# The sample's 32 FFN columns join the second 512 tokens as two tiles of 272, and reciprocal roots become one power on GpSimd

## The diff under test

In the four FFN stages that carry the sample, the 32 sample columns lie behind the second block of 512, and the 544 columns are worked as two blocks of 272. The residual is laid out so that they lie side by side too. Mixers and norms keep blocks of 512, 512 and 32. The sample's attention projection has a stage of its own, and the sample's last FFN goes with the first half of the prompt. In every reciprocal root, 11 VectorE operations are replaced by one power with exponent -0.5 on GpSimd.

```diff
@@ -393,8 +393,8 @@
 
     S = Sched(nc)
     A = nc.alloc_sbuf_tensor
-    xT = [A("xT0", [128, 2, 8, 512], F32), A("xT1", [128, 2, 8, 512], F32)]
-    xS = A("xS", [128, 8, 32], F32)
+    xA = [A("xA0", [128, 8, 512], F32), A("xA1", [128, 8, 512], F32)]
+    xB = [A("xB0", [128, 8, 544], F32), A("xB1", [128, 8, 512], F32)]
     hT = A("hT", [128, 8, 1056], BF16)
     act = A("act", [128, KA, 1056], BF16)
     wF = A("wF", [128, NWF, 2048], BF16)
@@ -504,16 +504,20 @@
         return v[:, 0:kt * ncol].rearrange("p (kt c) -> p kt c", kt=kt)
 
     def xv(p, c0, n):
-        return xT[p][:, c0 // 512, :, :] if c0 < 1024 else xS[:, :, 0:n]
+        return xA[p][:, :, :] if c0 == 0 else xB[p if c0 < 784 else 0][:, :, c0 - 512:c0 - 512 + n]
 
     def xk(p, c0, fc=None):
-        p = p if c0 < 1024 else 2
-        return [K("x", p, c0, f) for f in (range(8) if fc is None else fc)]
+        ks = {784: ((p, 512), (2, 1024)), 1024: ((2, 1024),)}.get(c0, ((p, c0),))
+        return [K("x", a, b, f) for (a, b) in ks for f in (range(8) if fc is None else fc)]
+
+    def hk_(c0, kt):
+        return [K("hT", z, kt) for z in ((512, 1024) if c0 == 784 else (c0,))]
 
     dma(PL, CB[:, 0:128], cbd[:, 0:128], [], [K("C0")], "cb", 128 * 128 * 4)
     S.op(DVE, lambda e: e.memset(CB[:, 128:256], 1.0), [], [K("C1")], dur=0.2)
     S.op(DVE, lambda e: e.memset(act[:, 0, 0:512], 0.0), [], [K("act", 0, 0)], dur=0.3)
     dma(SP, G[:], gains[:, :], [], [K("G")], "g", 32768)
+    S.op(PL, lambda e: e.memset(Gx[:, 6:7], -0.5), [], [K("half")], dur=0.2)
     v_ts(Gx[:, 0:4], G[:, 56:60], -1.0, None, MUL, None, [K("G")], [K("Gx")])
     v_ts(Gx[:, 4:6], G[:, 60:62], 0.5, None, MUL, None, [K("G")], [K("Gx")])
     identb = CB[:, B_ID:B_ID + 128]
@@ -521,11 +525,11 @@
 
     def load_x(p, c0, n, pieces, after=()):
         if n == 32:
-            dma(SP, xS[:, :, :], xs[:, :, :], list(after), xk(p, c0), "xs", 131072)
+            dma(SP, xB[0][:, :, 512:544], xs[:, :, :], list(after), xk(p, c0), "xs", 131072)
             return
         w = 8 // pieces
         for z in range(pieces):
-            dma(SP, xT[p][:, c0 // 512, z * w:z * w + w, :], xp[p * 2 + c0 // 512, :, z * w:z * w + w, :], list(after), xk(p, c0, range(z * w, z * w + w)),
+            dma(SP, (xB if c0 else xA)[p][:, z * w:z * w + w, 0:512], xp[p * 2 + c0 // 512, :, z * w:z * w + w, :], list(after), xk(p, c0, range(z * w, z * w + w)),
                 f"x{p}_{c0}_{z}", 262144 * w)
 
     def rsqrt_small(ps_in, bkey, rows, ncol, scale, keep=None):
@@ -538,12 +542,7 @@
         m, y, a, i0 = t
         hi, lo = smb[0:rows, j, 0:ncol], smb[0:rows, j, 8:8 + ncol]
         v_ts(m, ps_in, scale, EPS, MUL, ADD, [K("ps", bkey)], [k])
-        v_ts(i0.bitcast(I32), m.bitcast(I32), 1, None, ALU.logical_shift_right, None, [], [k])
-        v_ts(y.bitcast(I32), i0.bitcast(I32), -1.0, float(MAGIC), MUL, ADD, [], [k])
-        for _ in range(3):
-            v_tt(a, y, y, MUL, [], [k])
-            v_stt(a, a, -0.5, m, MUL, MUL, [], [k])
-            v_stt(y, a, 1.5, y, ADD, MUL, [], [k])
+        S.op(PL, lambda e: e.tensor_tensor(out=y, in0=m, in1=Gx[0:rows, 6:7].to_broadcast([rows, ncol]), op=ALU.pow), [K("half")], [k], dur=0.4)
         if keep is not None:
             hi, lo = smk[0:rows, keep, 0:ncol], smk[0:rows, keep, 8:8 + ncol]
             v_copy(hi, y, [k], [K("smk", keep)])
@@ -606,11 +605,11 @@
         def tile(jj, w_, c0, n, banks=None):
             wv, wk = w_
             v = w8(wv, 8, 256)
-            hk = [K("hT", c0, z) for z in range(8)]
+            hk = [k_ for z in range(8) for k_ in hk_(c0, z)]
             if banks:
                 bg, bu = banks
                 pg, pu = PSV(bg)[:, 0:n], PSV(bu)[:, 0:n]
-            elif n == 512:
+            elif n > 32:
                 bg, bu = bank("f"), bank("f")
                 pg, pu = PSV(bg)[:, 0:n], PSV(bu)[:, 0:n]
             else:
@@ -635,7 +634,7 @@
                         ins = e.matmul(R(PSV(b_)[:, 0:n]), lhsT=w8(w_[0], 8, 256)[:, kt, q * 128:q * 128 + 128],
                                        rhs=hT[:, kt, c0:c0 + n], start=(kt == 0), stop=(kt == 7), skip_group_check=True)
                     return ins
-                S.op(PE, fn, [pieces[kt // 2], K("hT", c0, kt)], [K("ps", b_) for b_ in bs_], dur=mmt(n, 2))
+                S.op(PE, fn, [pieces[kt // 2]] + hk_(c0, kt), [K("ps", b_) for b_ in bs_], dur=mmt(n, 2))
             return bs_
         rank = S.rank
 
@@ -644,7 +643,8 @@
             for (c0, n) in which:
                 norm(p, c0, n, gcol, hT[:, :, c0:c0 + n], K("hT", c0), sqF, "sqF", bank("m" if lead and c0 else "n"), after, kept=(l == 1 and f == 0), lead=bool(lead))
             S.rank = rank
-        norms((subs[2:] + subs[0:2]) if lead else subs)
+        three = len(subs) == 3
+        norms([(1024, 32), (0, 512), (512, 512)] if lead else ([(0, 512), (1024, 32), (512, 512)] if three else subs))
         for part, (j0, nj, wout) in enumerate(((0, KA, wfo0), (KA, KB_, wfo1))):
             first = 0
             if part == 0 and lead:
@@ -654,9 +654,8 @@
                 for z in range(4):
                     dma(PL, wF[:, 0, z * 512:z * 512 + 512], wfi[li, 0][:, z * 512:z * 512 + 512], xk(0, 512, [5]), [pk[z]], f"wfp{z}", 262144)
                 w_ = (wF[:, 0, :], K("wf", 0))
-                for (c0, n) in subs[0:2]:
+                for (c0, n) in subs:
                     tile(0, w_, c0, n, by_feature(w_, pk, c0, n))
-                tile(0, w_, *subs[2])
             elif part == 0:
                 first = NWF
                 ws = [load_w("wf", wfi[li, j], 2048) for j in range(first)]
@@ -680,8 +679,10 @@
                 v_stt(xv(p, c0, n)[:, m, :], PSV(b)[:, 0:n], 0.25, xv(p, c0, n)[:, m, :], MUL, ADD,
                       [K("ps", b)], xk(p, c0, [m]))
                 if last and part == 1:
-                    dst = y_p[:, m, p * 1024 + c0:p * 1024 + c0 + n] if c0 < 1024 else y_s[:, m, :]
-                    dma(SP, dst, xv(p, c0, n)[:, m, :], xk(p, c0, [m]), [], f"y{m % 4}_{c0}_{p}", 512 * n)
+                    np_ = min(n, 1024 - c0)
+                    dma(SP, y_p[:, m, p * 1024 + c0:p * 1024 + c0 + np_], xv(p, c0, n)[:, m, 0:np_], xk(p, c0, [m]), [], f"y{m % 4}_{c0}_{p}", 512 * np_)
+                    if np_ < n:
+                        dma(SP, y_s[:, m, :], xv(p, c0, n)[:, m, np_:n], xk(p, 1024, [m]), [], f"ys{m % 4}", 16384)
             tail = NWF if part == 1 and not last else 0
             for m in range(8 - tail):
                 w_ = load_w("wf", wout[li, m], nj * 128)
@@ -689,8 +690,10 @@
                     out_tile(m, w_, c0, n)
             if tail:
                 ws = [load_w("wf", wout[li, m], nj * 128) for m in range(8 - tail, 8)]
-                for (c0, n) in subs[0:1] + subs[2:] + subs[1:2]:
-                    for q in range(tail):
+                for q in range(tail):
+                    out_tile(8 - tail + q, ws[q], *subs[0])
+                for q in range(tail):
+                    for (c0, n) in subs[1:]:
                         out_tile(8 - tail + q, ws[q], c0, n)
 
     def gla(p, groups, Sst, SstB):
@@ -1274,7 +1277,7 @@
         rk[0] += 1
         fn(*a, **k)
 
-    C2, C3 = [(0, 512), (512, 512)], [(0, 512), (512, 512), (1024, 32)]
+    C2, C3, CR = [(0, 512), (512, 512)], [(0, 512), (1024, 32), (512, 512)], [(0, 512), (512, 272), (784, 272)]
     load_x(0, 1024, 32, 1)
     load_x(0, 0, 512, 4)
     stage(load_x, 0, 512, 512, 4)
@@ -1284,14 +1287,14 @@
         dma(PL, wg2[:], gla_g2[:, :], xk(0, 512), [K("wg2")], "wg2", 262144)
         dma(PL, CB[:, 256:B_END], cbd[:, 256:B_END], xk(0, 512), [K("CB")], "cb2", 128 * 610 * 4)
         load_x(1, 0, 512, 2, [K("act", 4, 0)])
-    stage(ffn, 0, 0, 0, C3, lead=1, hooks={4: later, 8: lambda: load_x(1, 512, 512, 2, [K("act", 8, 0)])})
+    stage(ffn, 0, 0, 0, CR, lead=1, hooks={4: later, 8: lambda: load_x(1, 512, 512, 2, [K("act", 8, 0)])})
     M0 = Mix(0)
     Sst, SstB = M0.take([128, 4, 256], F32)
     S.op(PL, lambda e: e.memset(Sst[:, :, :], 0.0), [], [K(SstB, h) for h in range(4)], dur=1.0)
     stage(gla, 0, [[(0, 512), (1024, 32)], [(512, 512)]], Sst, SstB)
     stage(ffn, 1, 0, 0, C2)
     stage(gla, 1, [[(0, 512)], [(512, 512)]], Sst, SstB)
-    stage(ffn, 0, 0, 1, C3)
+    stage(ffn, 0, 0, 1, CR)
     M1 = Mix(0)
     L1["KT"] = M1.take([128, 2, 2048], BF16)
     L1["KTs"] = M1.take([128, 2, 32], BF16)
@@ -1302,16 +1305,17 @@
     stage(kvproj, 0, C3)
     stage(ffn, 1, 0, 1, C2)
     stage(kvproj, 1, C2)
-    stage(ffn, 0, 1, 0, C3)
+    stage(ffn, 0, 1, 0, CR)
     stage(sample_setup)
     stage(attn_chunk, 0, 0, first=True)
     stage(attn_chunk, 0, 1)
     stage(attn_sample)
+    stage(attn_out, 0, [(1024, 32, L1["S"]["QS"][0], [K(L1["S"]["QS"][1])])])
     stage(ffn, 1, 1, 0, C2)
     stage(attn_chunk, 1, 0)
-    stage(attn_chunk, 1, 1, extra=(1,))
-    stage(ffn, 0, 1, 1, C2, last=True)
-    stage(ffn, 1, 1, 1, C3, last=True)
+    stage(attn_chunk, 1, 1)
```

(2 more changed lines are left out.)

## What the kernel has to compute

```python
def rmsnorm(x, g):
    return x * lax.rsqrt(jnp.mean(x * x, axis=-1, keepdims=True) + EPS) * g

def swiglu_ffn(x, w_in, w_out):            # 1024 -> 2 x 2688 -> 1024
    g, u = jnp.split(x @ w_in, 2, axis=-1)
    return (jax.nn.silu(g) * u) @ w_out

for layer in range(2):
    x = x + 0.5 * swiglu_ffn(rmsnorm(x, norm_gains[layer, 0]), ffn_w_in[layer, 0], ffn_w_out[layer, 0])
    h = rmsnorm(x, norm_gains[layer, 1])
    ...                                    # mixer; GLA heads, q and k have RMS norms of their own
    x = x + y
    x = x + 0.5 * swiglu_ffn(rmsnorm(x, norm_gains[layer, 2]), ffn_w_in[layer, 1], ffn_w_out[layer, 1])
    # after layer 0: shared k, v = proj(rmsnorm(x)), k normed per head and rotated
```

## The kernel as it stood

| | before |
|---|---|
| time, median of 3 | 2389.86 us (2387.09 to 2831.21) |
| the profiled execution | 2387.16 us, span of its slowest core 2385.6 us |
| TensorE busy | 2346.5 us (98%) |
| VectorE busy | 1366.6 us (57%), 3452 instructions |
| ScalarE busy | 609.8 us (26%) |
| GpSimd busy | 230.6 us (10%), 435 instructions |
| granted TensorE clock, by core | 0.995 to 0.998 |
| DMA | 225.31 MB, mean 94 GB/s |

### Its profile

The page is one execution under the profiler, slowest core; times in us unless marked ns, Lnnn a source line. Parts: engine busy times, 40 slices in busy tenths (PEclk is TensorE's granted clock), DMA queues, the critical chain, the costliest instruction groups (busy, mean ns, idle before and its releaser), DMA issues.

```text
span 2385.6 us, 45882 instructions; the slowest of 8 cores (2374.3 to 2385.6 us)
## 1 busy us (share of the span) xinstructions
PE 2346.5 (98%) x16642; PEld 1178.7 (49%) x16642; DVE 1366.6 (57%) x3452; ACT 609.8 (26%) x1109; POOL 230.6 (10%) x435
## 2 busy tenths in 40 slices
PE   7999999999999999999999999999999999999999
PEld 3444455555455555454445544445454444544444
DVE  5434666556556556566355634576766777764343
ACT  2201244234234243132012201222241332411010
POOL 1000000101100110000000100001111001000000
PEclk9999999999999999999999999999999999999999
DMA  7654464665645566555544643446866446355445
GB/s 135 148 97 64 72 131 91 108 107 86 101 80 93 87 103 116 89 94 101 96 66 82 121 75 65 78 71 97 137 112 101 75 69 102 59 113 98 71 72 117
DMA packets 80045, 225.31 MB, mean 94 GB/s; under 512 B 10416, under 2 KB 17488, under 8 KB 79184
## 3 DMA queue, kind: packets, MB, share of 16 engines
q0 software_dynamic: 63840, 191.91, 49.8%
q1 hardware_dynamic: 15984, 30.47, 3.9%
HBM read 398.82 MB, written 15.40 MB: 174 GB/s over the span
## 4 chain that ended last, share of the span: by engine, by line
PE 93%; DMA 2%; issue 2%; ACT 1%; DVE 1%; DVEq 0%; SPq 0%; ACTq 0%; POOLq 0%
PE ps L445 87%; PE ps L454 6%; DMA wF<-wfi 1%; ACT mix L462 1%; ACT L462 1%; DMA xT<-xp 0%; PE ps L635 0%; DVE hT L472 0%; DMA wM<-wo 0%; ACT th L462 0%; PE ps L802 0%; DVE sm L472 0%; DVE mix L469 0%; DVE mix L775 0%; DVE sm L469 0%
## 5 line engine op out<-in xcount | busy, mean ns | idle before, releaser
L445 PE MATMUL ps<-hT,wF 128*128 128x512 bf16 (+1 forms) x6688 | 1233.6, 339 | 4.5 <-DMA wF<-wfi 3.7
L445 PEld LDWEIGHTS ps<-hT,wF 128*128 128x128 bf16 x6688 | 548.1, 97 | 609.4 <-issue 15.4
L445 PE MATMUL ps<-act,wF 128*128 128x512 bf16 (+1 forms) x3360 | 615.4, 339 | 2.6 <-DVE act L469 2.6
L462 ACT ACTIVATE th<-ps 128x512 f32<-128x512 f32 (+1 forms) x420 | 211.0, 517 | 992.1 <-PE ps L445 917.5
L472 DVE SCALAR_TENSOR_TENSOR th<-th,ps 128x512 f32<-128x512 f32 (+1 forms) x420 | 241.2, 585 | 337.3 <-ACT th L462 333.9
L445 PEld LDWEIGHTS ps<-act,wF 128*128 128x128 bf16 x3360 | 275.2, 97 | 306.7 <-issue 7.4
L472 DVE SCALAR_TENSOR_TENSOR xT<-ps,xT 128x512 f32<-128x512 f32 x256 | 176.7, 690 | 268.8 <-PE ps L445 266.0
L469 DVE TENSOR_TENSOR act<-th,ps 128x512 bf16<-128x512 f32 (+1 forms) x420 | 244.4, 585 | 83.7 <-PE ps L445 69.7
L445 PE MATMUL ps<-mix,wM 128*128 128x512 bf16 (+1 forms) x1520 | 286.2, 338 | 0.3 <-DMA wM<-wo 0.3
L445 PEld LDWEIGHTS ps<-mix,wM 128*128 128x128 bf16 x1520 | 126.1, 97 | 136.2 <-issue 1.6
L485 POOL DMA_DIRECT2D wF<-wfi x171 | 90.5, 529 | 903.9 <-PE ps L445 759.3
(11 more groups left out here) (87 smaller groups left out, 1136.1 us busy)
## 6 DMA issues: line engine op xcount, KB each, us to landing
wF<-wfi POOLq DMA_DIRECT2D x167, 512.0 KB, 6.1
wF<-wfo POOLq DMA_DIRECT2D x64, 352.0 KB, 4.8
wF<-wfo POOLq DMA_DIRECT2D x64, 320.0 KB, 4.6
wM<-wgqk POOLq DMA_DIRECT2D x16, 512.0 KB, 5.9
wM<-wgv POOLq DMA_DIRECT2D x16, 512.0 KB, 6.1
wM<-wgr POOLq DMA_DIRECT2D x16, 512.0 KB, 5.7
wM<-wgo POOLq DMA_DIRECT2D x16, 512.0 KB, 5.2
y_p<-xT SPq DMA_DIRECT2D x32, 256.0 KB, 4.2
```

The source lines that it names most:

```text
L445: ins = e.matmul(R(out), lhsT=l, rhs=r, start=(start and i == 0), stop=(i == len(pairs) - 1))
L462: S.op(ACT, lambda e: e.activation(out=out, in_=R(in_), func=func, scale=scale, bias=bias), reads, writes, dur=0.19 + fsz(out) * 0.834e-3)
```

## Timing with the edit

Faster: a run takes 0.82% less time than it did.

The changed kernel takes 2368.78 us (median of 5), the kernel before 2387.09 us (median of 5). The ratio is 0.9918, 95% interval 0.9906 to 0.9930: 0.8% faster, inside the 2% band. Some executions, of either kernel, have one die at a clearly lower clock; ratios and all medians from here on leave them out, and by those the two kernels take 2367.6 and 2387.0 us.

The account below looks back on a forecast made before the run. The prediction took the kernel to be bound by TensorE, busy 2346.5 of 2385.6 us. It summed 2389 - 17 (blocks) - 2 (power) + 4 (waits and end) to about 2374 us, range 2360 to 2398.

Parts of the forecast that it names:

- largest term: In the four FFN stages with the sample, two 272-column matmuls replace 512 plus 32: 12 to 20 us saved, say 17.
- waits, late residuals and the end: New waits from powers and late sample residuals, 3 us, plus 1 us at the end for a last transfer of 512 columns.
- The power gives 1 or 2 us at the start: In the reciprocal roots, about 160 us leave VectorE, off the path nearly everywhere; a shorter norm chain saves 1 or 2 us.
- new waits cost 3 us: Powers slower than assumed or behind a 529 ns weight load, and sample residuals finishing last in their stages: 3 us added.
- Sample residuals that finish late, and the end: Residuals last in their stages share the 3 us of new waits; a last transfer of 512 columns adds 1 us.
- The rival: In GpSimd's in-order queue, powers and loads delay each other, holding TensorE 0.5 us at most roots: 40 us lost; no chance given.

Follow-up runs that it names:

- changed kernel with Newton rounds: The changed kernel with every reciprocal root again 11 VectorE operations instead of the power, the two blocks of 272 kept: 2382.0 us, ratio 0.9983 to the kernel before.
- the placement alone: The changed kernel with 11 VectorE operations per root and FFN blocks of 512, 512 and 32 again: 2398.6 us, ratio 1.0051 to the kernel before.

## Afterwards

### Why the prediction was right

**Main cause.** The kernel became 19.4 us faster (2387.0 to 2367.6) because blocks of 272 columns took 16.6 us out of the matmul streams and the power on GpSimd another 14.4 us, while the rest of the change cost 11.5 us. On the six cores whose records of matmuls are whole, TensorE's busy time fell by 17.8 us (2343.9 to 2326.1), and its idle time by 5.4 us (37.5 to 32.1). The three figures are steps between kernels: with the rest of the change alone (sample's work placed anew, Newton rounds, blocks of 512 and 32) the kernel took 2398.6 us; with the blocks of 272 added, 2382.0 us; with the power added too, 2367.6 us. The ratios to the kernel before are 1.0051 (1.0009 to 1.0093), 0.9983 (0.9940 to 1.0026) and 0.9918 (0.9906 to 0.9930). The shares depend on the order of the steps: the power alone, put into the kernel before, gave 8.4 us, which leaves 11.0 us for blocks and placement together. Blocks of 272 with the old placement were not run.

The forecast, 2374 us with 2360 to 2398, held. Its largest term was right (17 us forecast, 16.6 measured). That the rest came out so close is luck: the power was forecast at 2 us and gave 14.4, waits, late residuals and the end were forecast at 4 us and the placement cost 11.5, and these two errors nearly cancel.

**Blocks of 272 save 17 us, all on TensorE's path.** Right in mechanism and size. One FFN with the sample holds 1008 matmuls of 512 columns and 504 of 32 in 230.0 us, at 215.8 ns and some 24 to 25 ns. A tile of 48 matmuls took 7.31 us and takes 7.155 us, so a pair costs 9.7 ns less, times 2016 pairs makes 19.5 us; the step between kernels was 16.6 us. That 32 columns cost 25 ns and not 32 x 0.417 + 2.3 = 15.6 ns is a floor that short matmuls meet, and the saving is the difference. Every matmul here comes with a weight load of its own, so the runs do not show whether the matmul or its load sets the floor. The Trainium skill, "TensorE: Matmul & The Clock Gate", section "Wait — 56ns, not 53.3ns?", says that warm matmuls follow one another at N / 2.4 GHz plus about 2.5 ns, and never closer than about 25 ns; the traces agree, with 215.8 ns at 512 columns, 115.7 ns at 272 and about 25 ns at 32. The test for it: the same columns cut into 480 and 64 gave a tile of 7.16 us and again 2367.6 us. Evenness is not what pays. TensorE's busy time on the six cores says the same: 17.4 us less when only the width changes (2348.6 to 2331.2 us).

**The power gives 1 or 2 us at the start, since VectorE is off the path nearly everywhere; new waits cost 3 us.** This step failed. The power gave 8.4 us without the new blocks (2378.6 against 2387.0) and 14.4 us with them. VectorE is busy for only 57% of the span, but between 300 and 900 us, in the linear attention, TensorE waited for VectorE's results for 6.4 us in six waits. It was idle there for 8.3 us in all, and for 2.9 us with the power alone. A second part comes by the clock. The mean granted clock of the undisturbed runs was 0.9961 before, 0.9983 with the power alone, 0.9922 in the changed kernel with Newton rounds and 0.9966 in the changed kernel. Taking 1 minus the clock as time lost, about 9, 4, 19 and 8 us, some 5 of the 8.4 us and 10 of the 14.4 us are the clock's (an estimate, and an upper one, since idle time at the lower level is counted too). The feared waits were there and small: 6.2 us in 16 waits of TensorE for the numbers to be spread. With the 11 VectorE operations kept running beside the power, 3.4 us of gain were left of 8.4; but TensorE's idle time between 300 and 900 us still fell to 4.2 us, and over the span, on the six cores, it was 33.9 us, halfway between 37.5 before and 30.2 with the power alone. So the shorter path of a root and VectorE's freed list give about half each; the intervals of the times (0.9973 to 0.9993, and 0.9931 to 0.9980) just meet, so no sharper split is shown.

**Sample residuals that finish late, and the end, cost 1 us and a part of the 3.** Mis-sized: the placement costs 11.5 us when tested with Newton rounds. Of this about 7 us are the clock's (0.9932 against 0.9961 of 2390 us). The loss stands in the stretch of the first half's and the sample's attention. Windows of 1750 to 1900 us (columns: us, then busy us (count) of TensorE's matmuls, its weight loads, VectorE, ScalarE, GpSimd, then granted clock, DMA share, GB/s) on core 0 of the kernel before, of the placement alone, of the placement with blocks of 272, and of the changed kernel:

```profile
1750.00:1900.00 150.00, 150.00 (x1096) 74.12 (x1091) 103.35 (x261) 41.42 (x71) 16.55 (x31) 0.97 0.57 95
1750.00:1900.00 150.00, 140.69 (x1158) 71.15 (x1154) 99.43 (x252) 41.56 (x75) 16.72 (x31) 0.92 0.59 96
1750.00:1900.00 150.00, 142.08 (x1191) 79.64 (x1190) 104.51 (x297) 38.80 (x69) 16.61 (x31) 0.95 0.58 96
1750.00:1900.00 150.00, 148.17 (x1175) 80.38 (x1173) 91.08 (x187) 47.77 (x81) 27.61 (x35) 1.00 0.45 75
```

On the six cores with whole records TensorE was idle there for 0 to 1.6 us before and for 8.0 to 9.3 us with the placement alone. With the power the stretch is back at 1.1 to 1.9 us and a clock of 1.00, so a good part of what the placement cost, measured with Newton rounds, is also a part of what the power gave. In the placement with blocks of 272 TensorE waited in this stretch for results of VectorE for 3.8 us and for ScalarE's squares for 3.7 us. With Newton rounds and blocks of 272, shorter windows of it show what TensorE and its clock did:

```profile
1756.00:1760.00 4.00, 4.00 (x133) 3.80 (x129) 1.75 (x5) 2.61 (x8) 1.32 (x3) 1.00 0.79 84
1760.00:1764.00 4.00, 4.00 (x43) 2.35 (x41) 2.30 (x6) 2.24 (x7) 1.02 (x2) 0.54 1.08 180
1764.00:1768.00 4.00, 4.00 (x43) 1.89 (x42) 1.39 (x3) 1.73 (x4) 0.00 (x0) 0.50 0.86 169
...
1784.00:1788.00 4.00, 1.01 (x5) 0.38 (x4) 4.00 (x6) 0.00 (x0) 0.00 (x0) 0.95 0.47 79
1788.00:1792.00 4.00, 4.00 (x14) 1.47 (x12) 2.85 (x6) 0.00 (x0) 0.00 (x0) 0.62 0.02 4
...
1824.00:1828.00 4.00, 1.78 (x29) 1.12 (x27) 1.39 (x5) 2.12 (x3) 0.00 (x0) 1.00 0.05 10
1828.00:1832.00 4.00, 2.52 (x21) 1.30 (x22) 1.08 (x7) 1.10 (x2) 0.00 (x0) 0.57 0.00 0
```

On this core, the slowest, TensorE was idle for 8.5 us between 1750 and 1900 us with a mean clock of 0.93; on the slowest core of the kernel before for 1.4 us with 0.98. What the placement costs outside this stretch once the power is in was not measured: blocks and placement together gave 11.0 us on top of the power, and the blocks 16.6 to 19.5 us, which leaves an estimated 5.6 to 8.5 us. Nor was it measured which part of the placement makes the cost: the order of the residuals, of the norms, or the last FFN's place. The end itself did not change: after the last VectorE operation began, the kernel before ran 5.1 us more, the changed one 5.5 us.

**The rival: powers and weight loads hold each other up in GpSimd's queue, 2412 us.** It did not come, although one power took 1.17 us in the mean and not 0.4. GpSimd is busy for 14% of the span, and TensorE waited for FFN weights for 6.6 us in all, against 3.7 us before.

**What the forecast did not see: a block with the sample in it takes the sample's dependences along.** With the sample's attention projection put back into the stage of the second half's last attention, and all else as in the changed kernel, the time was 2462.0 us (ratio 1.0321, 1.0304 to 1.0339). The first half's last FFN then waits for that attention, and no longer fills TensorE during it: busy for 58.0 of 100 us between 1900 and 2000 us, where the changed kernel has 98.2. So the sample's last FFN can go with the first half only if the sample's projection comes early. Whether wide blocks with the sample's last FFN left with the second half would do without the new stage was not run.

### What to carry to other kernels

A short moving block is charged by a floor per matmul, so add its columns to a neighbour and cut the sum so that every part stays above the floor (64 columns did here, 32 did not). But each column that joins a block brings its dependences along: look at what that block fills on TensorE, and make its latest input early first. An engine that is busy for half the span may still set TensorE's idle time in the stages where TensorE waits on it; read that idle time stage by stage, with the granted clock beside it, before calling the engine off the path.

### What the runs showed of the hardware

- Matmuls of 128x128 weights follow one another at 215.8 ns for 512 columns, 115.7 ns for 272 and about 25 ns for 32; the rhythm with 480 and 64 fits 2.3 ns + 0.417 ns a column.
- A power of small f32 tiles on GpSimd takes 0.56 us for 1 number per partition, 0.70 for 2, 1.03 for 4 and 1.66 for 8: about 0.4 us and 0.16 us for each number, where the 11 VectorE operations took about 1.8 us.
- TensorE's granted clock fell to its lower level, 1.2 GHz, after short lulls within an otherwise full stretch: in the windows between 1784 and 1792 us of the kernel with Newton rounds and blocks of 272, 3 of 4 us idle, then 0.62 in the next 4 us. It also fell, to 0.54 and then 0.50, right after 4 us of 133 short matmuls (most of them of 32 columns or fewer) that the record calls fully busy. The power alone and the kernel with Newton rounds and blocks of 272 differ by 14 us of TensorE's idle time (30.2 and 43.8 us, means of six cores) and by 0.006 in the mean clock, another 14 us by estimate; the time alone cannot tell the two apart.
